# Recurrent mixer: the values of all heads projected as one group with tokens in the partitions

### What does this kernel compute?

```python
h = rmsnorm(x, mix_norm[l])
q_a, f_a, i_a, g_a, u_b = split(h @ w_in[l])       # 4 heads of 128 each, and 4 pool groups
q, z, v = q_a, f_a, i_a                             # per head: (T, 128); v are the values
k = (1 - lb) * sigmoid(-z); f = 1 - k
S_t = diag(f_t) S_{t-1} + k_t outer v_t             # recurrence over the tokens
o_t = S_t^T q_t
o = o * rsqrt(mean(o * o) + EPS) * hgrn_norm * silu(g_a)
x = x + concat([o, multiscale_pool(u_b)]) @ w_out[l]
```

### What was edited?

The four value columns of a layer become one group of four quarters: the normalised tokens are the stationary operand and the four heads' weights the moving one, so tokens come out in the partitions (order of heads 1, 3, 0, 2), in PSUM banks 0 to 3. ScalarE evicts them with the norm as a factor per partition; `rstdt` makes that factor per token from four one-column sums. The values of heads 1 and 3, which are needed back to front, are multiplied by a mirrored identity (`flip`) in two halves, `vback`, and copied out by ScalarE. The first pair's gate columns and the `hsilu` step move behind levels 0 to 2, and the second pair's columns are spread over later levels. The four transposes per head and the turning buffer are gone. The core of the diff:

```diff
     for l in range(LAYERS):
         ffn("ffn1_w1_2", "ffn1_w3_2", "ffn1_w2_2", l, 0.5, norm, f"mix_norm_2_{l}")
         norm += 1
-        s.norms.append(("rstd", norm))
+        s.norms += [("rstd", norm), ("rstdt", norm)]
         needx = {k: [("xl", (norm, k))] for k in range(DC)}
 
         def pair_jobs(pr):
 
             out = []
-            for ws, hhs in (((0, 1), (0, 1)), ((2,), (0, 1)), ((3,), (0, 1))):
-                for hh, w in [(hh, w) for hh in hhs for w in ws]:
-                    h = 2 * pr + hh
-                    c = ("HQ", "HF", None, "HG")[w]
-
-                    def go(h=h, hh=hh, w=w, c=c):
-                        nonlocal needx
-                        if c:
-                            column("w_in_2", l, 4 * w + h, rhs="x", n=T, evac="scale", dst=(f"{c}{pr}", hh), need=needx,
-                                   backwards=hh == 1 and c != "HG", factor=(l, h) if c == "HQ" else None)
-                            needx = {}
-                        else:
-                            free = [("v", (l, h - 2))] if h >= 2 else []
-                            j = column("w_in_2", l, 8 + h, rhs="x", n=T, evac="scale", dst=("HVT", hh), free=free, backwards=hh == 1)
-                            vturn(id=(l, h), src=("HVT", hh), nt=NT, dst=(f"HV{pr}", hh), need=("evac", j))
-                    out.append(go)
+            for hh, w in ((0, 0), (0, 1), (1, 0), (1, 1), (0, 3), (1, 3)):
+                h = 2 * pr + hh
+                c = ("HQ", "HF", None, "HG")[w]
+
+                def go(h=h, hh=hh, w=w, c=c):
+                    nonlocal needx
+                    column("w_in_2", l, 4 * w + h, rhs="x", n=T, evac="scale", dst=(f"{c}{pr}", hh), need=needx,
+                           backwards=hh == 1 and c != "HG", factor=(l, h) if c == "HQ" else None)
+                    needx = {}
+                out.append(go)
             return out
+
+        def head_values():
+
+            return s.group("w_in_2", l, [8 + h for h in (1, 3, 0, 2)], [kept(("HV", 0))] * 4, rhs="x", nt=NT, bank=0,
+                           rc=("rstdt", norm), head=l)
+
+        def backwards(half):
+            step("vback", l=l, half=half)
 
         def pool_column(g):
             column("w_in_2", l, 16 + g, rhs="x", n=T, evac="scale", dst=("U", 0))
...
         memload()
 
         first_pair = pair_jobs(0)
-        for k, go in enumerate(first_pair):
+        for k, go in enumerate(first_pair[:4] + head_values()):
             go()
             if k == 3:
                 hprep(0, s.njobs - 1)
             memparts[k]()
         memsum()
-        step("hsilu", l=l, pr=0, need=("evac", s.njobs - 1))
         second_pair = pair_jobs(1)
-        levels(0, [[second_pair[0]], [second_pair[1]], [second_pair[2]], [second_pair[3]],
-                   [lambda: pool_job(1)], [second_pair[4], lambda: pool_rest(1)], [lambda: pool_job(2)],
-                   [second_pair[5], lambda: pool_rest(2)], [lambda: pool_job(3)],
-                   [second_pair[6], lambda: pool_rest(3)]])
+        levels(0, [[first_pair[4], lambda: backwards(0)], [first_pair[5], lambda: backwards(1)],
+                   [second_pair[0], lambda: step("hsilu", l=l, pr=0, need=("evac", s.njobs - 2))], [second_pair[1]],
+                   [lambda: pool_job(1)], [second_pair[2], lambda: pool_rest(1)], [lambda: pool_job(2)],
+                   [second_pair[3], lambda: pool_rest(2)], [lambda: pool_job(3)],
+                   [second_pair[4], lambda: pool_rest(3)]])
 
         def between(first):
             evacuated = s.njobs - 2
...
             step("poolsum", l=l, g=0)
             hprep(1, evacuated)
         first, second = heads_out(0, between)
-        second_pair[7]()
+        second_pair[5]()
         second[0]()
         pooled(0)
         jk = {}
...
         HS = area("h_tot", 12, [P, 2, T])
         QT = area("h_qt", 16, [P, 2, T])
         HG = [area(f"h_g{s}", o, [P, 2, T]) for s, o in ((0, 24), (1, 50))]
-        HV = [area(f"h_v{s}", o, [P, 2, T]) for s, o in ((0, 28), (1, 54))]
+        HV = area("h_v", 50, [P, NHEAD, T])
+        HVB = area("h_vb", 58, [P, 2, T])
         AD = area("h_ad", 32, [P, 2, NT, P])
         A128 = area("h_a128", 36, [P, 2, 2, P])
         A256 = area("h_a256", 38, [P, 2, 2, 2 * P])
-        HVT = area("hvt_sb", 58, [P, 2, T])
         MIXH, MIXL = (area(n, o, [P, DC, T], F32R) for n, o in (("mix_hi", 62), ("mix_lo", 78)))
         UB = area("pool_u", 94, [P, 3, T])
         HSD = area("h_sd", 100, [P, T])
...
                         mm = pe.matmul(O[:, t:t + 1], SSUM[:, t * P:(t + 1) * P], ones[:, 0:1], start=True, stop=True)
                     mm.then_inc(*sig("sum", (kind, a["n"])))
                     free["O"] = ("rci", (kind, a["n"], "ms"))
+                elif kind == "rstdt":
+                    pe.wait_ge(*on("xs", (a["n"], DC - 1)))
+                    wait_free("S0")
+                    for t in range(NT):
+                        mm = pe.matmul(PS[:, 0, t:t + 1], SSUM[:, t * P:(t + 1) * P], ones[:, 0:1], start=True, stop=True)
+                    mm.then_inc(*sig("sum", (kind, a["n"])))
+                    free["S0"] = ("rci", (kind, a["n"], "ms"))
                 elif kind == "gpart":
                     g, u, r = a["g"], a["u"], a["unit"] % RING
                     xhi, xlo = parts[a["rhs"]] if a["rhs"] != "mem2" else (MH2, ML2)
...
                         order.sort(key=lambda at: at[1])
                     for t, kk in order:
                         b, tt = a["bank"] + t, slice(t * P, (t + 1) * P)
-                        if u == 0 and kk == 0:
+                        if a["head"] is not None and u == 0 and t == 0 and kk == 0:
+                            wait_free("S0", "S1", "T0", "T1")
+                            for c, slot in enumerate(("S0", "S1", "T0", "T1")):
+                                free[slot] = ("hv", (a["head"], c))
+                        elif a["head"] is None and u == 0 and kk == 0:
                             if b == 3:
                                 wait_free("T1")
                                 free["T1"] = ("gev", (g, t))
...
                         mm = pe.transpose(TURN[a["slot"]][:, c * P:(c + 1) * P], sd[:, c * P:(c + 1) * P], ident[:, :])
                     mm.then_inc(*sig("hrt", a["id"]))
                     free[a["slot"]] = ("hn", a["id"])
-                elif kind == "vturn":
-                    pe.wait_ge(*on(*a["need"]))
+                elif kind == "vback":
+                    l, half = a["l"], a["half"]
+                    if not half:
+                        pe.wait_ge(*on("setup", "flip"))
+                    pe.wait_ge(*on("hv", (l, NT - 1)))
                     wait_free("O")
-                    src = buf(a["src"])
-                    for t in range(a["nt"]):
-                        mm = pe.transpose(O[:, t * P:(t + 1) * P], src[:, t * P:(t + 1) * P], ident[:, :])
-                    mm.then_inc(*sig("vt", a["id"]))
-                    free["O"] = ("v", a["id"])
+                    for c in range(2):
+                        t = NT - 1 - 2 * half - c
+                        mm = pe.matmul(O[:, 2 * c * P:2 * (c + 1) * P], flip[:, :], HV[:, 0:2, t * P:(t + 1) * P],
+                                       start=True, stop=True)
+                    mm.then_inc(*sig("vt", (l, half)))
+                    free["O"] = ("v", (l, half))
                 elif kind == "score":
                     i, h, t, what = a["i"], a["h"], a["t"], a["kind"]
                     if t == 0:
...
                     l, pr, hh = a["l"], a["pr"], a["hh"]
                     pe.wait_ge(*on("lvd", (l, pr, 7)))
                     pe.wait_ge(*on("far", (l, pr, 9)))
-                    pe.wait_ge(*on("v", (l, 2 * pr + hh)))
+                    pe.wait_ge(*on("v", (l, 1)) if hh else on("hv", (l, NT - 1)))
                     wait_free("O")
-                    v = HV[pr][:, hh, :]
+                    v = HVB[:, pr, :] if hh else HV[:, 2 + pr, :]
 
                     near, far = A128[:, hh, :, :], A256[:, hh, :, :]
                     terms = [[(0, AD[:, hh, 0, :]), (1, near[:, 0, :]), (2, far[:, 0, 0:P]), (3, far[:, 1, 0:P])],
...
                     copy(hi, raw_m, col(a["gain"], m)).then_inc(*sig("mh", (n, m)))
                 elif kind == "rstd":
                     root(a["n"])
-                elif kind in ("rstdc", "rstdmc"):
+                elif kind == "gevac" and a["head"] is not None:
+                    t = a["t"]
+                    act.wait_ge(*on("rc", a["rc"]))
+                    act.wait_ge(*part_done(a))
+                    copy(HV[:, :, t * P:(t + 1) * P], PS[:, t, :].rearrange("p (c d) -> p c d", d=P), rstd_col("x", t))\
+                        .then_inc(*sig("hv", (a["head"], t)))
+                elif kind in ("rstdc", "rstdmc", "rstdt"):
                     act.wait_ge(*on("rci", (kind, a["n"])))
-                    cells = RC[:, 0:NT] if kind == "rstdc" else RC[:, NT:NT + NM // P]
```

(37 more changed lines are left out.)

### What did one profiled run look like?

The page is one execution under the profiler, slowest core; times in us unless marked ns, Lnnn a source line. Parts: engine busy times, 40 slices in busy tenths (PEclk is TensorE's granted clock), DMA queues, the critical chain, the costliest instruction groups (busy, mean ns, idle before and its releaser), DMA issues.

```text
span 3237.0 us, 39617 instructions
## 1 busy us (share of the span) xinstructions
PE 3210.3 (99%) x14786; PEld 2631.6 (81%) x14786; DVE 1694.7 (52%) x2482; ACT 1165.2 (36%) x1847; POOL 0.2 (0%) x4
## 2 busy tenths in 40 slices
PE   9999999999999999999999999999999999999998
PEld 7777778788888888888887888888888888788887
DVE  6564446564544545346765554344543676465443
ACT  5663555542222222233533322222222344332222
POOL 0000000000000000000000000000000000000000
PEclk9999999999999999999999999999999999999999
DMA  4323223232222222232321222222223223132222
GB/s 146 101 95 98 95 97 109 74 121 97 97 98 98 92 96 97 98 114 78 118 85 65 92 97 97 98 98 93 96 97 106 93 98 111 46 104 97 93 96 91
DMA packets 90697, 313.32 MB, mean 97 GB/s; under 512 B 10193, under 2 KB 12625, under 8 KB 90193
## 3 DMA queue, kind: packets, MB, share of 16 engines
q1 hardware_dynamic: 83376, 294.69, 27.3%
q10 hardware_dynamic: 7200, 16.97, 1.7%
HBM read 309.52 MB, written 2.10 MB: 96 GB/s over the span
## 4 chain that ended last, share of the span: by engine, by line
PE 97%; DVE 1%; ACT 1%; issue 1%; DMA 0%; DVEq 0%; ACTq 0%
PE ps L1091 30%; PE ps L1093 30%; PE ps L1092 30%; PE ps L1278 1%; PE ps L1362 1%; PE ps L1167 1%; PE ps L1267 1%; PE ps L1256 1%; PE ps L1375 0%; PE ps L1399 0%; PE ps L1310 0%; PE ps L1293 0%; PE ps L1259 0%; PE ps L1314 0%; PE ps L1304 0%
## 5 line engine op out<-in xcount | busy, mean ns | idle before, releaser
L1091 PE MATMUL ps<-x_hi,whi 128*128 128x512 f32 x2400 | 945.1, 394 | 0.0
L1093 PE MATMUL ps<-x_hi,wlo 128*128 128x512 f32 x2400 | 934.7, 389 | 0.0
L1092 PE MATMUL ps<-x_lo,whi 128*128 128x512 f32 x2400 | 933.9, 389 | 0.0
L1416 ACT ACTIVATE whi<-raw 128x1024 fp32r<-128x1024 f32 (+1 forms) x555 | 583.1, 1053 | 896.1 <-DMA raw<-in_weights 893.9
L1703 DVE TENSOR_TENSOR wlo<-raw,whi 128x1024 fp32r<-128x1024 f32 x553 | 675.0, 1223 | 419.9 <-ACT whi L1416 411.3
L1091 PEld LDWEIGHTS ps<-x_hi,whi 128*128 128x128 f32 x2400 | 450.7, 188 | 97.2 <-issue 3.9
L1093 PEld LDWEIGHTS ps<-x_hi,wlo 128*128 128x128 f32 x2400 | 450.5, 188 | 94.7
L1092 PEld LDWEIGHTS ps<-x_lo,whi 128*128 128x128 f32 x2400 | 450.8, 188 | 94.3 <-issue 2.4
L1091 PE MATMUL ps<-h_hi,whi 128*128 128x512 f32 (+1 forms) x902 | 346.4, 384 | 0.0
L1093 PE MATMUL ps<-h_hi,wlo 128*128 128x512 f32 (+1 forms) x902 | 346.2, 384 | 0.0
L1092 PE MATMUL ps<-h_lo,whi 128*128 128x512 f32 (+1 forms) x902 | 346.2, 384 | 0.0
(11 more groups left out here) (289 smaller groups left out, 3302.9 us busy)
## 6 DMA issues: line engine op xcount, KB each, us to landing
raw<-in_weights SPq DMA_DIRECT2D x553, 512.0 KB, 3.3
bias<-in_biasB ACTq DMA_DIRECT2D x16, 384.0 KB, 3.2
bias<-in_biasA ACTq DMA_DIRECT2D x16, 256.0 KB, 3.1
mem_raw<-in_mem ACTq DMA_DIRECT2D x3, 1024.0 KB, 7.1
x_res<-in_x SPq DMA_DIRECT2D x8, 256.0 KB, 6.8
x_res<-in_x ACTq DMA_DIRECT2D x8, 256.0 KB, 3.2
out_x<-x_res SPq DMA_DIRECT2D x16, 128.0 KB, 1.9
raw<-in_weights SPq DMA_DIRECT2D x2, 256.0 KB, 4.2
```

Source lines behind the costliest of these rows:

```text
L1091: pe.matmul(out, hi, xhi, start=start, stop=False)
L1092: pe.matmul(out, hi, xlo, start=False, stop=False)
L1093: return pe.matmul(out, lo, xhi, start=False, stop=stop)
L1416: return act.activation(out, in_, ACT.Copy, scale=scale)
```

### How fast was the old version?

| | before |
|---|---|
| median of 3 runs | 3240.13 us |
| the profiled execution's own time | 3238.78 us |
| its span | 3237.0 us |
| TensorE matmul (PE) busy | 3210.3 us, 99%, 14786 instructions |
| VectorE (DVE) busy | 1694.7 us, 52% |
| ScalarE (ACT) busy | 1165.2 us, 36% |
| chain that ended last | PE 97% |
| granted TensorE clock | 9 tenths or more in all 40 slices |

### What did the forecast say?

The prediction took TensorE to set the time, busy 3210.3 of 3237.0 us. Its terms, -4.8 + 2.1 + 1.1 + 2.2 = +0.6 us, led to a forecast of 3240.7 us, 3236 to 3245 in 8 of 10 cases.

### What happened to the run time?

New time over old: 1.0019, so close to no change.

The changed kernel takes 3245.7 us (median of 22 runs, 3242.77 to 3246.91) against 3238.84 us before on the same chip: a ratio of 1.0019, with a 95% interval of 1.0013 to 1.0025. It is slower by 6.9 us of medians, 0.21%; by the ratio it is 0.19%. The bound of 0.2% that the forecast drew lies inside the interval, so on which side of it the change falls can't be told; that it is slower can. The profiled execution took 3246.33 us, with a span of 3244.4 us; TensorE is busy 3214.2 us, 3.9 us more than before, and idle 3.5 us more.

The account below looks back on a forecast made before the run.

Parts of the forecast that it names:

- The bound of 0.2% that the forecast drew: Whole kernel's time against before: faster by over 0.2% given 0.05, within 0.2% given 0.90, slower by over 0.2% given 0.05.
- the sum behind the forecast: TensorE's time: -4.8 us transposes, +2.1 us flip products, +1.1 us one-column sums, +2.2 us new waits, together +0.6 us.
- the bank and the length of the wait: First flip product behind the memory norm's sums waits for their PSUM bank some 1.1 us, 2.2 us in two layers.
- the eight flip products: New plain f32 products of 128x128 by 128x256 on TensorE, priced at 0.26 us each, 2.1 us in all.
- the eight one-column sums: New sums on TensorE, priced at 0.135 us each, 1.1 us in all.
- the transposes: 32 transposes of the values leave TensorE's stream, taking off 4.8 us.
- the evictions and the moved columns: Eight evictions going from VectorE to ScalarE are off the path, priced at nothing; columns moved into levels were a feared risk.
- The feared slower end: Columns moved into the 20 first-pair levels, VectorE 17.26 of 20 us busy: 0.5 us wait each, about 3250 us.

### What the prediction had right, and why its time was too low

The forecast was a change too small to be told from zero, within 0.2%, with 3240.7 us and a range up to 3245 us. The change is slower beyond its interval, and the median, 3245.7 us, lies 0.7 us over the range and 5.0 us over the point. That the ratio, 1.0019, still lies inside 0.2% is luck: its interval reaches to 1.0025, and the sum behind the forecast said +0.6 us where +6.9 us was measured. The point is off by less only because it started from the median of three runs of the kernel before, 3240.13 us, which over 22 runs is 3238.84 us.

**The main cause.** The first flip product of each layer was put right behind the memory norm's sums and waits 1.24 us for their PSUM bank; in that wait, in one layer or in both, TensorE's granted clock falls to half. With the flips moved one level later, and nothing else, the kernel took 3240.39 us instead of 3245.7 us: 5.3 us of a loss of 6.9 us. A kernel with useless products in the place of the wait puts some 2.4 us of them down to the wait and 2.9 us to the clock.

**Right: the bank and the length of the wait.** The prediction read from the trace of before that VectorE, in a reciprocal, would read the sums about 1.1 us after they ended, and so put 2.2 us for the waits of the first flip in the two layers. The trace of the changed kernel shows 1.24 us each, 2.5 us.

**Missed: the clock.** The prediction priced the wait at its own length and put nothing for the clock. But with TensorE idle for 0.56 us and, after a few one-column sums, for 1.24 us more, the granted clock fell from 1.00 to 0.50 in the first layer, and the flips and the level behind them ran at 1.2 instead of 2.4 GHz: the first half's flips took 2.04 us there and 1.10 us in the second layer, where it did not fall. One fall costs about 1.4 us. With five useless products per layer in the place of the wait the clock stayed at 1.00 and the kernel took 3242.81 us, 2.9 us less. The Trainium skill, page "TensorE: Matmul & The Clock Gate", section "What's actually happening", says that "the default state is throttled, and activity releases the throttle". The trace agrees: the granted clock is 0.53 in the 2 us from 1478 us, in which TensorE is busy throughout, and 1.00 in the next 2 us.

**Missed: the number of instructions of a product in plain f32.** The prediction put 2.1 us for the eight flip products and 1.1 us for the eight one-column sums: it divided a row's busy time by its count of instructions and multiplied by the count of products in the program. A plain f32 product runs as two instructions, so the trace has sixteen of each: 4.1 us for the flips with the clock undisturbed (5.2 us in the changed kernel) and 1.9 us for the sums. With these counts and the measured wait the sum is -4.8 + 4.1 + 1.9 + 2.5 = +3.7 us instead of +0.6 us, not far from the 4.4 us by which the fastest runs differ (3242.77 against 3238.38 us). Three instructions of a rounded (fp32r) product of the same shape, from the changed kernel's timeline, stand 0.12 us apart:

```profile
2643.72 0.28 PE L1095 MATMUL ps<-mem_lo_a,whi 128*128 128x256 f32 x1
2643.84 0.28 PE L1096 MATMUL ps<-mem_hi,wlo 128*128 128x256 f32 x1
2643.96 0.28 PE L1094 MATMUL ps<-mem_hi,whi 128*128 128x256 f32 x1
```

Two flip products in plain f32, the second half of the second layer with the clock at 1.00, hold TensorE until the next product starts:

```profile
2569.98 1.02 PE L1256 MATMUL ps<-h_v,flip 128*128 128x256 f32 x4
2570.84 1.07 PE L1380 MATMUL ps<-h_qt,h_q 128*128 128x128 f32 x8
```

That is 0.86 us from start to start, 0.43 us for one, 3.6 times as long as the rounded product. The Trainium skill, page "FP8 and Floating Point Precision", section "TensorE Precision Notes", gives four passes through the array for a true FP32 product; the trace, with 3.6, comes near that and stays a little under it.

**Slightly over: the transposes.** They were taken off at their busy time, 4.8 us. Pipelined against their neighbours they are worth less. The kernel before, first mixer:

```profile
1452.94 0.39 PE L1093 MATMUL ps<-x_hi,wlo 128*128 128x512 f32 x1
1453.17 0.60 PE L1239 MATMUL ps<-ident,hvt_sb 128*128 128x128 f32 x4
1453.53 0.47 PE L1091 MATMUL ps<-x_hi,whi 128*128 128x512 f32 x1
1453.84 0.39 PE L1092 MATMUL ps<-x_lo,whi 128*128 128x512 f32 x1
```

Projections start 0.23 us apart. The second one behind the transposes starts 0.67 us after the first transpose instead of 0.23 us, so four transposes cost 0.44 us; that makes about 3.5 us for the eight groups, an estimate from this one. And with the flips left out, transposes gone and sums added, the kernel was only 1.5 us faster than before, where the busy times say 4.8 - 1.9 = 2.9 us. Likewise the flips in a place where nothing waits cost 2.9 us of time for 4.1 us of busy time, so in the corrected sum of +3.7 us these two errors nearly cancel.

**Right: the evictions and the moved columns cost nothing.** TensorE has no other new wait in the mixers, and without the flips, with the evictions and the moved columns in place, the kernel took 3237.53 us against 3239.07 us before. The feared slower end, half a microsecond of wait in each of twenty levels, did not come.

**The sum by medians.** -1.5 us for the group in place of columns and transposes (3239.07 to 3237.53 us), +2.9 us for the flips where nothing waits (3240.39 us), +2.4 us for the wait, paid as useless work (3242.81 us), +2.9 us for the clock behind it (3245.7 us): +6.6 us, against 6.9 us measured. The last step compares two sets of runs. Some runs also lose about 1.4 us to a fall of the clock in the opening; the profile of the changed kernel shows it, and the two clusters of the kernel before make it likely there. The changed kernel with a longer warm-up in the opening took 3245.06 us, which does not settle how many of the changed kernel's runs that concerns; it stays open, and with it up to about 0.6 us of the last term.

### What carries over to other kernels?

Before a small product is put behind another one in the same PSUM bank, look up who reads the bank and when that engine is free; one step later in the order, here one level, made the wait vanish. On a kernel that TensorE bounds, price a wait with what the clock may do behind it, and price plain f32 products by the trace's instructions (two for each product in this trace), not by the count in the program. Taking a busy time off in full overstates what goes, as pipelined neighbours share it.

### What did the runs show of the hardware?

- At two waits of TensorE, 0.56 and 1.24 us, with 0.58 us of one-column sums between them, the granted clock fell from 1.00 to 0.50 in three of four places profiled: in one layer of the changed kernel and in both layers of the one with a longer warm-up. The 0.56 us alone, in the kernel with the flips moved, left it at 1.00 in the run profiled. With five useless products in the gap the clock stayed up and the kernel took 2.9 us less.
- The opening of one and the same kernel can have such a fall or not: without the flips the runs lie at 3236.85 to 3237.53 us and at 3238.49 to 3238.82 us, and the profiled run of the upper cluster shows a granted clock of 0.59 from 8 to 12 us.
